# Order of the six weight slots of an expert item in the stream: down slots first in the first twelve looped items

## The diff under test

In the first six turns of the loop (items 2 to 13) SyncE asks for an item's two down slots and then for its four gate/up slots; in the other turns it keeps the order of before. Each request waits for the same value of the same semaphore as before. The loop is split in two.

```diff
+DOWN_FIRST = 6
+assert DOWN_FIRST < MIN_ITEM // 2 - 1
...
-        def moe_item_sp(sp, it, q):
+        def moe_item_sp(sp, it, q, down_first):
 
             e = moe_expert(sp, it * 2 + q)
-            for b in range(RING):
-                sp.wait_ge(S("moe_slot"), it * PAIR_SLOTS + ITEM_SLOTS * (q - 1) + b + 1)
-                moe_load(sp, e, q, b)
-            for b in range(RING, ITEM_SLOTS):
-                sp.wait_ge(S("moe_slot"), it * PAIR_SLOTS + ITEM_SLOTS * (q - 2) + b + 1)
+            up, down = range(RING), range(RING, ITEM_SLOTS)
+            for b in ([*down, *up] if down_first else [*up, *down]):
+                reader = q - 1 if b < RING else q - 2
+                sp.wait_ge(S("moe_slot"), it * PAIR_SLOTS + ITEM_SLOTS * reader + b + 1)
                 moe_load(sp, e, q, b)
...
-            with sp.Fori(0, last) as it:
+            with sp.Fori(0, DOWN_FIRST) as it:
                 for q in (2, 3):
-                    moe_item_sp(sp, it, q)
+                    moe_item_sp(sp, it, q, True)
+            with sp.Fori(DOWN_FIRST, last) as it:
+                for q in (2, 3):
+                    moe_item_sp(sp, it, q, False)
```

## The program it belongs to

```python
gu = xb @ w_gu[e] + b_gu[e]
gate = jnp.minimum(gu[:, :D_EXPERT], SWIGLU_LIMIT)
up = jnp.clip(gu[:, D_EXPERT:], -SWIGLU_LIMIT, SWIGLU_LIMIT)
glu = gate * jax.nn.sigmoid(SWIGLU_ALPHA * gate)
return ((up + 1.0) * glu) @ w_down[e] + b_down[e]
```

## The kernel as it stood

| what | value |
| --- | --- |
| median of three runs | 2078.05 us |
| lowest, highest | 2077.67, 2080.44 us |
| the profiled execution, its time and its span | 2078.04 us, 2076.0 us |
| PE busy | 2013.3 us, 97% of the span |
| bytes read | 596.20 MB |
| DMA rate in the page's slices from 1200 us on | 428 to 429 GB/s |
| PE, gate/up of item 2 ends, gate/up of item 4 ends | 1155.16, 1210.52 us |
| chain that ended last, shares | PE 82%, DMA 15%, DVE 2% |

### One profiled run, no edit

How to read it: one execution, slowest core, us unless ns; L and a number is a source line. 1 busy time by engine, 2 the same in 40 slices (tenths; PEclk the granted TensorE clock), 3 DMA queues, 4 the chain that set the end, 5 groups by cost and what they waited for, 6 DMA issues and landing times.

```text
span 2076.0 us, 24415 instructions
## 1 busy us (share of the span) xinstructions
PE 2013.3 (97%) x10095; PEld 1152.5 (56%) x10095; DVE 611.2 (29%) x1215; ACT 287.9 (14%) x659; POOL 45.1 (2%) x62
## 2 busy tenths in 40 slices
PE   8999999999999999999999999999999999999997
PEld 7777598847868588846754333333333333333332
DVE  0377444402288420003662111111111111111112
ACT  1425100001335210002510000000000000000001
POOL 0021000000021000000000000000000000000000
PEclk9999999999999999999999999999999999999999
DMA  7430188854330054444558999999999999999996
GB/s 313 153 132 2 41 314 303 344 218 174 137 136 28 21 212 173 162 175 148 222 200 369 400 429 428 429 428 428 428 428 429 429 428 428 428 428 429 429 428 292
DMA packets 44127, 598.21 MB, mean 288 GB/s; under 512 B 5040, under 2 KB 5344, under 8 KB 8320
## 3 DMA queue, kind: packets, MB, share of 16 engines
q1 hardware_dynamic: 44064, 597.30, 70.4%
HBM read 596.20 MB, written 1.07 MB: 288 GB/s over the span
## 4 chain that ended last, share of the span: by engine, by line
PE 82%; DMA 15%; DVE 2%; issue 0%; ACT 0%; SPq 0%; DVEq 0%
PE ps L2085 17%; DMA ring<-in_stream 15%; PE ps L1326 15%; PE ps L2133 8%; PE ps L1347 7%; PE ps L381 6%; PE ps L2059 3%; PE ps L1253 3%; PE ps L2074 2%; PE ps L340 2%; PE ps L398 2%; PE ps L2170 2%; PE ps L1559 1%; PE ps L1725 1%; PE ps L1130 1%; PE ps L1147 1%
## 5 line engine op out<-in xcount | busy, mean ns | idle before, releaser
L2085 PE MATMUL ps<-ring,HT 128*64 128x512 f32 x2176 | 480.7, 594 | 25.3 <-DMA ring<-in_stream 24.4
L2085 PEld LDWEIGHTS ps<-ring,HT 128*64 128x64 f32 x2176 | 152.3, 137 | 347.2 <-issue 284.7
L1326 PE MATMUL ps<-SB,ring 128*128 128x256 f32 (+1 forms) x1536 | 306.0, 362 | 3.3 <-DVE SB L313 3.3
L1326 PEld LDWEIGHTS ps<-SB,ring 128*128 128x128 f32 x1536 | 271.9, 190 | 36.8 <-DVE SB L313 3.7
L2133 PE MATMUL ps<-SB,HT 128*64 128x512 f32 x1088 | 249.4, 612 | 0.9 <-ACT HT L2196 0.9
L2133 PEld LDWEIGHTS ps<-SB,HT 128*64 128x64 f32 x1088 | 77.1, 140 | 170.2 <-issue 170.2
L2241 DVE TENSOR_SCALAR HT<-ps 128x512 f32<-128x512 f32 x34 | 23.5, 692 | 456.3 <-PE ps L2085 456.3
L1347 PE MATMUL ps<-ring,HT 128*128 128x512 f32 x352 | 151.7, 592 | 0.0
L2190 ACT ACTIVATE HT<-HT 128x512 f32<-128x512 f32 x34 | 21.4, 629 | 850.5 <-DVE HT L2241 850.5
L381 PE MATMUL ps<-SB,ring 128*128 128x256 f32 x576 | 126.8, 383 | 1.3 <-DMA ring<-in_stream 1.3
L381 PEld LDWEIGHTS ps<-SB,ring 128*128 128x128 f32 x576 | 110.8, 193 | 17.0 <-issue 1.6
(11 more groups left out here) (428 smaller groups left out, 1726.6 us busy)
## 6 DMA issues: line engine op xcount, KB each, us to landing
ring<-in_stream SPq DMA_DIRECT2D x210, 2048.0 KB, 18.5
SB<-in_stream SPq DMA_DIRECT2D x68, 2048.0 KB, 29.8
SB<-in_ln SPq DMA_DIRECT2D x8, 512.0 KB, 9.4
CST<-in_const SPq DMA_DIRECT2D x1, 1362.0 KB, 5.6
PAR<-in_layer SPq DMA_DIRECT2D x2, 558.5 KB, 11.2
X<-in_x SPq DMA_DIRECT2D x1, 1024.0 KB, 4.9
HN<-in_head_norm SPq DMA_DIRECT2D x2, 512.0 KB, 11.9
out<-X SPq DMA_DIRECT2D x2, 512.0 KB, 2.6
```

Of the source, the lines that this page charges most:

```text
L1326: m = pe.matmul(ps[:, 2 * (f % 2) + a, j * T + cols.start:j * T + cols.stop], w[:, k, a, j * P:(j + 1) * P], XT[:, k, cols], start=k == 0, ...
L2085: m = pe.matmul(ps[HD * half:HD * (half + 1), a, :], XE[:, 2 * b + k, q * SLOTS_E:(q + 1) * SLOTS_E], w[:, k, a, half, :], start=False, st ...
```

## On the chip

About level: a run takes 0.32% less time than it did.

The kernel became faster: 2070.50 us (median of seven runs, 2068.64 to 2073.58) against 2077.67 us (seven runs, 2075.63 to 2080.44), a ratio of 0.9968 with a 95% interval of 0.9959 to 0.9977. That is 7.2 us by the medians and 6.6 us by the ratio. The forecast was 2071.8 us.

A forecast was written before the change was run, and what follows sets the result against it. The prediction took the weight stream, its bytes plus its holes, to bound the end. Holes of 9.3 us less 3 left save about 6.3 us, giving 2071.8 us, range 2069.5 to 2076.5 us.

The forecast's parts named there:

- The stream sets the end: Expert items: TensorE, 55.4 us a pair, catches the stream, about 58.7 us, waiting first at 1378 us; then the end follows the stream.
- The first hole closes, the second stays: Before item 2's slots the 6.5 us hole goes; before item 3's down slots some 3 us replaces the 2.8 us hole.
- The saving, 6.3 us: Idle stream removed near the start of the expert items: 9.3 less 3, about 6.3 us.
- The 9.3 us: Idle stream before the change, in three windows with DMA shares 0.66, 0.69 and 0.72, 9.3 us together.
- The 3 us: Hole left ahead of item 3's down slots: backlog until about 1136.5 us, slots free at 1137.9 us, start-up about 1.4 us.
- The price: Gate/up slots land 9.8 us later in order, 3.5 us net; TensorE waits from about item 9; old order from item 14 repays.
- The strongest way to the other side: At the switch of orders the stream runs dry; the 3.5 us stay as loss, 2081.5 us; chance of slower 0.03.

## Afterwards

### Why the prediction was right

The main cause of the measured outcome: the expert stage ends with the stream of weights, and the change took 5 to 7 us of idle time (holes) out of the stream near its start. There were two holes before: the first from about 1107 to 1114 us, ahead of item 2's gate/up slots, the second from about 1143 to 1147 us, ahead of item 3's. In the profiled executions, counted in bytes missing against the steady 429 GB/s, the idle time fell from 10.9 to 5.8 us, and the last gate/up slot landed 5.2 us earlier after item 1's request (968.9 us after it, 974.1 us before). The profiled execution of the change had a short dip of TensorE's clock just ahead of the second hole. With down slots first in all items, in an execution without that dip, the idle time was 4.0 us, 6.9 us less than before. The medians moved by 7.2 us, and the ratio of 0.9968 is 6.6 us.

**The stream sets the end.** The prediction said that TensorE, at 55.4 us for a pair of items, catches up with the stream at 58.7 us for a pair, and that time saved in the stream is then time saved. This held. From the landing of the last gate/up slot to the end were 26.5 us before and 26.6 us after, and in six kernels (before, the change, and down slots first in one, two, four or all items) that landing follows the stream's idle time, and in the last the two slots of order, to within 0.4 us.

**The first hole closes, the second stays.** The prediction put item 2's down requests at 1105.0 and 1108.5 us, just as the stream ran dry at 1107 us, and said that a hole would stay ahead of item 3's down slots, because these wait for item 1's down product. The first closed (279 GB/s became 403). The second stayed, as 3.6 us by bytes without a clock dip and 5.2 us with one. The prediction put the first hole at nothing after the change; a dent of 0.4 to 0.7 us stayed in its place. Item 2's down slots were asked for 29.9 us after item 1's request, which is 1105.3 us in the execution of before, and there the stream ran dry at about 1106.5 us (115 GB/s from 1106 to 1108 us). That is 1.2 us ahead, and from a request to full rate the stream took 1.7 us (below); the estimate from both is a dent of 0.5 us. That the two holes belong together was shown by a kernel that reordered item 2 alone: its first hole closed too, its second grew, the idle time was 11.0 us and the ratio 1.0001. Down slots asked for early only bring later requests forward in the queue; they are worth something when the next request also comes in time. The Trainium skill, in "DMA: Bandwidth & Descriptors", section "Anatomy of one DMA — SWDGE (gpsimd) path", states that DMA engines don't wait on semaphores, since the wait happens at the issuing engine before dispatch. The trace agrees for SyncE's queue: with item 2 alone reordered the stream moved 0 GB/s from 1138 to 1144 us (267 and 151 GB/s in the two windows of 10 us around them) while SyncE stood at item 3's first request.

**The saving, 6.3 us.** The sum was 9.3 less 3. Both terms were low. The 9.3 us came from the busy share of the DMA engines, which stands above the bytes moved while the stream starts (0.55 of the time busy at 0.27 of the bytes); by bytes it is 10.9 us. The 3 us came from times and a start-up of 1.4 us for which no row was given; with the dent it was 4.0 us. The two misses of 1.6 and 1.0 us largely cancel, which is luck: 10.9 less 4.0 = 6.9 us. The forecast of 2071.8 us was 1.3 us above the measured 2070.50 us and the range held it; 0.4 us of this comes from the time of before, 2078.05 us in three runs and 2077.67 us in seven. The start-up was more than 1.4 us: before, item 3's first request left at 1145.04 us, and the bytes moved up to 1148 us are those of a full stream from about 1146.7 us on, 1.7 us later. The Trainium skill, in "DMA: Bandwidth & Descriptors", section "Latency and other measured facts", has about 0.6 us to the first byte of a transfer issued by SyncE. The trace's 1.7 us is not the same thing, since it is the time to an equal amount moved by all 16 engines. The first byte took longer than the page's figure too, at item 2's first gate/up request in the kernel before: it left at 1112.2 us, and nothing had moved by 1113.0 us, at least about 0.8 us later (window of the kernel before):

```profile
1112.50:1113.00 0.50, 0.50 (x4) 0.14 (x2) 0.00 (x0) 0.00 (x0) 0.00 (x0) 1.00 0.00 0
```

**The price is paid back.** The prediction said that gate/up slots land 9.8 us later in the order, that TensorE waits for them from about item 9, and that the old order from item 14 on gives the time back. The trace has all three. TensorE first waits for item 9. The last gate/up slot of item 13 landed at 1467.69 us against 1462.18 us before, 5.5 us later (3.5 us was the forecast; the later start of that execution adds 0.9 us and its clock dip about 1.7 us, and the larger saving takes off 0.6 us). Item 19's landed at 1634.09 us against 1638.36 us, 4.3 us earlier. Between them lie 9.8 us, exactly two slots. A kernel that never changed the order back took 2081.08 us, a ratio of 1.0027 to the kernel before, although its stream had the least idle time: the two slots stayed at the end as a loss.

**The strongest way to the other side** was a stream that runs dry where the order changes back, with 2081.5 us. It didn't happen at item 14: the stream moved 427 to 429 GB/s in every window of 10 us from 1440 to 1500 us. The mechanism is real, though, and shows when the order changes back early: with only items 2 and 3 reordered a hole of 3.5 us opened behind them (ratio 0.9989), with items 2 to 5 one of 2.0 us (ratio 0.9980), of which a clock dip just before it explains an estimated 1.7 us. In both executions TensorE did not yet wait for the stream there.

**What stays open.** Whether four reordered items are truly 1.2 parts in 1000 behind twelve was not measured side by side; the 2.0 us hole would be 1.0 of them, but most of it hangs on the clock dip of that one profiled execution. And the kernel with all items reordered lies 12 us behind the change by the two ratios, where the order explains 9.8 us; the intervals of the two ratios, over 2 us either way for the one and under 2 us for the other, leave room for that, and no more was tried. The start-up of 1.7 us, too, is read from one place in one execution.

### What to carry to other kernels

Where a stream of weights sets the end, look at its idle time and not at who is waiting: a hole near the start costs its full length at the end, even while the compute engine is busy throughout. With requests issued in order, put first the one whose buffer comes free first, and check the next request too, since a filled hole can only have moved. Then, once the stream has a backlog, go back to the order in which the last item's data is needed, or the reordering is paid for at the end.

### What the runs showed that was not expected

A dip of TensorE's clock costs the stream nothing in one place and its full length in another. In the profile before, the granted clock was 0.83 in the window from 1270 to 1280 us and a down product there took 8.71 us instead of 7.02 us; the stream had a backlog, and it kept its 426 to 431 GB/s. After, a dip to 0.83 fell in the window from 1120 to 1130 us. TensorE had been busy without a break before it. Its middle (windows of the kernel after):

```profile
1124.00:1126.00 2.00, 2.00 (x6) 0.93 (x5) 1.86 (x3) 0.55 (x1) 0.00 (x0) 1.00 0.99 426
1126.00:1128.00 2.00, 2.00 (x6) 0.76 (x6) 0.00 (x0) 0.00 (x0) 0.00 (x0) 0.65 1.10 459
1128.00:1130.00 2.00, 2.00 (x6) 0.43 (x4) 0.00 (x0) 0.00 (x0) 0.00 (x0) 0.50 0.92 393
```

A granted clock of 0.50 is the lower level, 1.2 GHz. Item 1's down product, and so the request of item 3's down slots, came about 1.7 us later than without it, and the hole before that request was 5.2 us by bytes ((116 + 106) x 10 / 429), where the kernel with all items reordered, without a dip there, had 3.6 us (154 x 10 / 429). In the kernel with only items 2 to 5 reordered an equal dip fell on item 4's down product, just ahead of the request where the order changes back, and went with a hole of 2.0 us. The cost is not peculiar to the new order: in the kernel before, item 3's first gate/up request also stood behind item 1's down product, so the same dip should have widened its second hole as well. No profiled execution of that kernel had a dip there.
